# Expert loop: scatter and gather products in float32r, gather with the permutation stationary

## The edit

The scatter multiplies the permutation with a float32r head (osb) and a residual (osl) of the item's output, two products per block; VectorE computes osl. The gather of the next item's tokens is split: in blocks 2 and 3 the permutation is stationary and the head and residual of the normalised tokens (xrh, xrl, kept in the space of xTh and xTl) are moved in 512-column products; ScalarE copies the gathered rows to xer, and four transposes per half, at the places where the gather products stood, give the transposed tile. xrh and xrl are computed once ahead of the loop. The first item's gather keeps its form. The counters per item go from 7 to 9.

```diff
--- before.py
+++ after.py
@@ -202,9 +202,11 @@
         sb("embed_space", [P, 3 * 512 + TB * D], where=mo)
         xeh = sb("xeh", [P, KD, P], F32R, where=mo)
         xel = sb("xel", [P, KD, P], F32R, where=mo)
-        Pm = sb("Pm", [P, TB, P], where=mo)
-        PmT = sb("PmT", [P, S], where=mo)
-        osb = sb("osb", [P, D], where=mo)
+        Pm = sb("Pm", [P, TB, P], F32R, where=mo)
+        PmT = sb("PmT", [P, S], F32R, where=mo)
+        osb = sb("osb", [P, D], F32R, where=mo)
+        osl = sb("osl", [P, D], F32R, where=mo)
+        xer = sb("xer", [P, D], where=mo)
         msg = sb("msg", [P, BANK], where=mo)
         hm = sb("hm", [P, 2, BANK], where=mo)
         hth = sb("hth", [P, 4, P], F32R, where=mo)
@@ -342,12 +344,18 @@
         t_ps = sem("t_ps")
         hth_done = sem("hth_done")
         ht_done = sem("ht_done")
+        osh_done = sem("osh_done")
         osb_done = sem("osb_done")
+        xrh_done = sem("xrh_done")
+        xrl_done = sem("xrl_done")
         y_out = sem("y_out")
         fin_done = sem("fin_done")
 
 
         HM0, HT0, OS0 = 2, 1, 1
+
+        xrh = xTh[:, :, :].rearrange("p k s -> p (k s)").rearrange("p (t d) -> p t d", t=TB)
+        xrl = xTl[:, :, :].rearrange("p k s -> p (k s)").rearrange("p (t d) -> p t d", t=TB)
 
         U_FFN0, U_PLE0, U_KV, U_FFN1 = 4, 8, 10, 14
 
@@ -791,6 +799,9 @@
                 .then_inc(pTh_done, 1)
             hi_to(C_MOE + 3)
 
+            act.wait_ge(pe_used, C_RT + 1)
+            for t in range(TB):
+                nc.scalar.activation(xrh[:, t, :], xn[:, t, :], ACT.Copy).then_inc(xrh_done, 1)
             for half in range(2):
                 act.wait_ge(m_ps, half + 1)
                 nc.scalar.activation(xeh[:, 4 * half:4 * half + 4, :],
@@ -803,9 +814,15 @@
                 c0 = nc.scalar.snap(i * EC)
                 uses = nc.scalar.snap(i * (16 * EC // RAW))
                 i7 = nc.scalar.snap(i * 7)
+                i9 = nc.scalar.snap(i * 9)
+
+                def slot_rows(half):
+                    act.wait_ge(m_ps, i9 + (2 + 5 + half + 1))
+                    nc.scalar.activation(xer[:, BANK * half:BANK * (half + 1)], ps[:, 7, :], ACT.Copy)\
+                        .then_inc(m_ev, 1)
 
                 def gathered(half):
-                    act.wait_ge(m_ps, i7 + (2 + 5 + half + 1))
+                    act.wait_ge(m_ps, i9 + (2 + 7 + half + 1))
                     act.wait_ge(pe_used, c0 + (C_MOE + 6 * NJ - 4))
                     nc.scalar.activation(xeh[:, 4 * half:4 * half + 4, :],
                                          ps[:, 7, :].rearrange("p (a n) -> p a n", n=P), ACT.Copy)\
@@ -829,11 +846,13 @@
                         nc.scalar.activation(msg[:, :], ps[:, 2 * (j % 2), :], ACT.Silu).then_inc(msg_done, 1)
                     if c % 6 == 5 and c // 6 < NJ - 1:
                         hidden_T(c // 6)
+                    if c in (12, 18):
+                        slot_rows(c // 6 - 2)
                     if c == 6 * NJ - 5:
                         gathered(0)
                 act.wait_ge(pe_used, c0 + (C_MOE + EC))
                 nc.scalar.activation(osb[:, :], ps[:, 5:7, :].rearrange("p a n -> p (a n)"), ACT.Copy)\
-                    .then_inc(osb_done, 1)
+                    .then_inc(osh_done, 1)
 
             n_item = nc.scalar.snap(over + E)
             c1 = nc.scalar.snap(n_item * EC)
@@ -1185,8 +1204,9 @@
             lo_to(C_RT + 1)
             v.memset(posit[:, :, :], -1.0)
             link(v.memset(combo[:, :, :], 0.0))
-            v.memset(osb[:, :], 0.0).then_inc(osb_done, OS0)
-            v.memset(PmT[:, :], 0.0).then_inc(ht_done, HT0)
+            v.memset(osb[:, :].bitcast(F32), 0.0)
+            v.memset(osl[:, :].bitcast(F32), 0.0).then_inc(osb_done, OS0)
+            v.memset(PmT[:, :].bitcast(F32), 0.0).then_inc(ht_done, HT0)
             v.memset(hm[:, :, :], 0.0).then_inc(hm_done, HM0)
             lo_to(C_RT + 2)
             add_block(R_WO, C_WO + 3)
@@ -1273,6 +1293,11 @@
             dve.wait_ge(xeh_done, 2)
             tokens_lo(1, 6)
 
+            for t in range(TB):
+                dve.wait_ge(xrh_done, t + 1)
+                v.tensor_tensor(xrl[:, t, :], xn[:, t, :], xrh[:, t, :].bitcast(F32), ALU.subtract)\
+                    .then_inc(xrl_done, 1)
+
             dve.wait_ge(meta_done, 1)
             over = v.value_load(metai[0:1, 0:1], min_val=0, max_val=3)
 
@@ -1285,6 +1310,7 @@
             with dve.Fori(0, over + E) as i:
                 c0 = v.snap(i * EC)
                 i7 = v.snap(i * 7)
+                i9 = v.snap(i * 9)
 
                 def hidden_lo(j):
                     dve.wait_ge(hth_done, i7 + (j + 1))
@@ -1301,7 +1327,7 @@
                         gathered_lo(1)
                     split_lo(C_MOE + c + 3, shift=c0)
                     if c in (1, 3, 5, 7):
-                        dve.wait_ge(m_ps, i7 + (2 + c // 2 + 1))
+                        dve.wait_ge(m_ps, i9 + (2 + c // 2 + 1))
                         add_scatter(c // 2, i).then_inc(m_ev, 1)
                     if c == 3 or (c > 3 and c % 6 == 1):
                         j = 0 if c == 3 else c // 6
@@ -1309,7 +1335,7 @@
                         v.tensor_tensor(hm[:, j % 2, :], ps[:, 2 * (j % 2) + 1, :], msg[:, :], ALU.mult)\
                             .then_inc(hm_done, 1)
                     if c == 9:
-                        dve.wait_ge(m_ps, i7 + (2 + 4 + 1))
+                        dve.wait_ge(m_ps, i9 + (2 + 4 + 1))
                         v.tensor_copy(PmT[:, :], ps[:, 7, 0:S]).then_inc(m_ev, 1)
                         for t in range(TB):
                             last = v.tensor_scalar(Pm[:, t, :], iota, posit[:, t, bass.ds(i + 2, 1)], None, ALU.is_equal)
@@ -1318,8 +1344,11 @@
                         hidden_lo(c // 6)
                     if c == 6 * NJ - 5:
                         gathered_lo(0)
+                dve.wait_ge(osh_done, i + 1)
+                v.tensor_tensor(osl[:, :], ps[:, 5:7, :].rearrange("p a n -> p (a n)"), osb[:, :].bitcast(F32),
+                                ALU.subtract).then_inc(osb_done, 1)
             n_item = v.snap(over + E)
-            m0 = v.snap(n_item * 7)
+            m0 = v.snap(n_item * 9)
             for k in range(4):
                 dve.wait_ge(m_ps, m0 + (2 + k + 1))
                 add_scatter(k, n_item, 7 - k).then_inc(fin_scatter, 1)
@@ -1701,24 +1730,43 @@
                 for c in range(4):
                     for t in range(TB):
                         o = P * (4 * half + c)
-                        last = mm(ps[:, bank, P * c:P * c + P], xn[:, t, o:o + P], Pm[:, t, :], start=t == 0, stop=t == 1)
+                        last = mm(ps[:, bank, P * c:P * c + P], xn[:, t, o:o + P], Pm[:, t, :].bitcast(F32),
+                                  start=t == 0, stop=t == 1)
                 last.then_inc(m_ps, 1)
 
+            def gather_rows(half):
+
+                cs = slice(BANK * half, BANK * (half + 1))
+                for t in range(TB):
+                    mm(ps[:, 7, :], Pm[:, t, :], xrh[:, t, cs], start=t == 0, stop=False)
+                    last = mm(ps[:, 7, :], Pm[:, t, :], xrl[:, t, cs], start=False, stop=t == 1)
+                last.then_inc(m_ps, 1)
+
+            def gather_T(half):
+
+                for c in range(4):
+                    o = P * (4 * half + c)
+                    last = nc.tensor.transpose(ps[:, 7, P * c:P * c + P], xer[:, o:o + P], ident)
+                last.then_inc(m_ps, 1)
+
             def scatter(k, bank=7):
 
                 t, n = divmod(k, 2)
-                mm(ps[:, bank, :], PmT[:, P * t:P * t + P], osb[:, BANK * n:BANK * (n + 1)], start=True, stop=True)\
-                    .then_inc(m_ps, 1)
+                cs = slice(BANK * n, BANK * (n + 1))
+                mm(ps[:, bank, :], PmT[:, P * t:P * t + P], osb[:, cs], start=True, stop=False)
+                mm(ps[:, bank, :], PmT[:, P * t:P * t + P], osl[:, cs], start=False, stop=True).then_inc(m_ps, 1)
 
             pe.wait_ge(p_ready, 1)
             gather(0)
             gather(1, 6)
             pe.wait_ge(pTl_done, 2)
+            pe.wait_ge(xrl_done, 2)
             pe.wait_ge(meta_done, 1)
             over = nc.tensor.value_load(metai[0:1, 0:1], min_val=0, max_val=3)
             with pe.Fori(0, over + E) as i:
                 c0 = nc.tensor.snap(i * EC)
                 i7 = nc.tensor.snap(i * 7)
+                i9 = nc.tensor.snap(i * 9)
 
                 def gate_up(c, j, half):
 
@@ -1751,7 +1799,7 @@
                                            j == 0 and f == 0, j == NJ - 1 and f == 3)
                         last.then_inc(pe_used, 1)
 
-                pe.wait_ge(m_ev, i7 + 2)
+                pe.wait_ge(m_ev, i9 + 2)
                 c = 0
                 for j in range(NJ):
                     pe.wait_ge(hm_done, i7 + (HM0 + j - 1))
@@ -1760,36 +1808,41 @@
                     if j < 2:
                         if j == 0:
```

(25 more changed lines are left out.)

## The program it belongs to

```python
def moe_ffn(x, w_router, w_gu, w_down):
    logits = (x @ w_router).astype(jnp.float32)
    top_val, top_idx = lax.top_k(logits, TOP_K)          # 2 of 8 experts
    top_w = jax.nn.softmax(top_val, axis=-1)
    combine = jnp.sum(jax.nn.one_hot(top_idx, N_EXPERTS, dtype=jnp.float32) * top_w[..., None], axis=-2)
    combine = combine.astype(x.dtype)
    y = jnp.zeros_like(x)
    for e in range(N_EXPERTS):
        y = y + combine[..., e:e + 1] * swiglu(x, w_gu[e], w_down[e])   # w_gu 1024 x 7168, w_down 3584 x 1024
    return y
```

## Where the time went without the edit

| | before |
|---|---|
| time, median of 3 runs (range) | 1670.56 us (1670.34 to 1673.68) |
| span of the profiled execution | 1668.8 us |
| TensorE matmuls busy | 1576.9 us (94%) |
| VectorE busy | 1236.9 us (74%) |
| ScalarE busy | 1038.8 us (62%) |
| chain that ended last, share of TensorE | 84% |
| chain, share of VectorE / ScalarE | 9% / 3% |

### Profiler output for the unedited kernel

One profiled execution on the slowest core, in us unless ns is written; L12 is line 12 of the kernel. 1 busy time (PEld: TensorE's weight loads), 2 busy tenths in 40 slices (PEclk: granted clock), 3 DMA queues, 4 the chain that ended last, 5 costly groups with the idle time before them and its releaser, 6 DMA issues.

```text
span 1668.8 us, 21770 instructions
## 1 busy us (share of the span) xinstructions
PE 1576.9 (94%) x8257; PEld 1323.9 (79%) x8257; DVE 1236.9 (74%) x962; ACT 1038.8 (62%) x940; POOL 15.0 (1%) x27
## 2 busy tenths in 40 slices
PE   5999999989867899999999999999999999999997
PEld 5879999879767678878878878877877877887875
DVE  5774444467458578888888878878878878878884
ACT  4753434365356357777676677776776767767763
POOL 1000000000000000000000000000000000000000
PEclk8989999999889999999999999999999999999999
DMA  9459555455301369999989989989989989989950
GB/s 320 157 103 290 194 177 181 173 184 173 107 1 51 133 229 364 346 321 356 368 305 351 366 313 345 366 318 342 364 316 343 364 316 345 365 314 343 366 220 26
DMA packets 207516, 442.96 MB, mean 265 GB/s; under 512 B 9115, under 2 KB 53243, under 8 KB 207468
## 3 DMA queue, kind: packets, MB, share of 16 engines
q1 hardware_dynamic: 204492, 431.41, 73.0%
q0 software_dynamic: 2688, 10.10, 2.9%
q10 hardware_dynamic: 288, 0.79, 0.2%
HBM read 438.07 MB, written 4.19 MB: 265 GB/s over the span
## 4 chain that ended last, share of the span: by engine, by line
PE 84%; DVE 9%; ACT 3%; issue 2%; DMA 1%; SPq 0%; DVEq 0%; ACTq 0%
PE ps L1342 21%; PE ps L1344 21%; PE ps L1343 21%; PE ps L1371 4%; PE ps L1372 4%; PE ps L1373 4%; DVE wlo L863 2%; PE ps L1710 2%; ACT whi L525 2%; PE ps L1737 1%; PE ps L1704 1%; DMA raw<-in_rg_w_in_dram 1%; DVE xTl L905 1%; PE ps L1442 1%; DVE Ssb L1157 1%
## 5 line engine op out<-in xcount | busy, mean ns | idle before, releaser
L863 DVE TENSOR_TENSOR wlo<-raw,whi 128x2048 fp32r<-128x2048 f32 x409 | 932.2, 2282 | 312.0 <-ACT whi L525 310.9
L525 ACT ACTIVATE whi<-raw 128x2048 fp32r<-128x2048 f32 x409 | 779.5, 1908 | 429.9 <-PE ps L1344 318.9
L1342 PE MATMUL ps<-whi,xeh 128*128 128x512 f32 x896 | 365.7, 408 | 1.6 <-DVE xel L1239 1.6
L1344 PE MATMUL ps<-whi,xel 128*128 128x512 f32 x896 | 354.2, 395 | 0.0
L1343 PE MATMUL ps<-wlo,xeh 128*128 128x512 f32 x896 | 354.1, 395 | 0.0
L1342 PEld LDWEIGHTS ps<-whi,xeh 128*128 128x128 f32 x896 | 168.5, 188 | 42.8 <-issue 5.6
L1343 PEld LDWEIGHTS ps<-wlo,xeh 128*128 128x128 f32 x896 | 168.6, 188 | 41.1 <-issue 3.8
L1344 PEld LDWEIGHTS ps<-whi,xel 128*128 128x128 f32 x896 | 168.5, 188 | 40.8
L1371 PE MATMUL ps<-xTh,whi 128*128 128x256 f32 x608 | 175.1, 288 | 13.3 <-DVE xTl L905 13.0
L1342 PE MATMUL ps<-whi,hth 128*128 128x512 f32 x448 | 181.1, 404 | 4.7 <-DVE htl L1291 4.7
L1344 PE MATMUL ps<-whi,htl 128*128 128x512 f32 x448 | 177.2, 396 | 0.0
(11 more groups left out here) (279 smaller groups left out, 1507.2 us busy)
## 6 DMA issues: line engine op xcount, KB each, us to landing
raw<-in_moe_w_gu_dram SPq DMA_DIRECT2D x224, 1024.0 KB, 5.1
raw<-in_moe_w_down_dram SPq DMA_DIRECT2D x112, 1024.0 KB, 4.9
raw<-in_ffn_w_gu_dram SPq DMA_DIRECT2D x24, 1024.0 KB, 5.2
raw<-in_ffn_w_down_dram SPq DMA_DIRECT2D x12, 1024.0 KB, 4.9
raw<-in_rg_w_in_dram SPq DMA_DIRECT2D x8, 1024.0 KB, 12.3
raw<-in_ple_w_gate_dram SPq DMA_DIRECT2D x8, 1024.0 KB, 4.8
raw<-in_rg_w_out_dram SPq DMA_DIRECT2D x4, 1024.0 KB, 9.2
raw<-in_nsa_w_q_dram SPq DMA_DIRECT2D x4, 1024.0 KB, 5.4
```

The source lines that it names most:

```text
L525: nc.scalar.activation(whi[:, n % SPL, 0:width], raw[:, n % RAW, 0:width], ACT.Copy)\
L863: v.tensor_tensor(wlo[:, n % SPL, 0:width], raw[:, n % RAW, 0:width], whi[:, n % SPL, 0:width].bitcast(F32), ALU.subtract).then_inc(lo_don ...
L1342: mm(to, sh, mh_, start=start, stop=False)
L1344: return mm(to, sl, mh_, start=False, stop=stop)
```

## A guess before measuring

TensorE was taken to pace the expert loop at 128.76 us per item. About -0.85 us per item (-6.8 for eight), +2.3 ahead and +2 at the end summed to -2.5 us: 1668.0 us, range 1663.5 to 1672.5.

## Measured

Change in run time: +0.57%.

| | before | after |
|---|---|---|
| time, median (range) | 1670.45 us (1669.71 to 1678.39), 8 runs | 1683.12 us (1677.92 to 1689.25), 8 runs |
| span of the profiled execution | 1668.8 us | 1681.6 us |
| mean granted TensorE clock, profiled execution | 0.975 | 0.964 |
| first gather starts at | 582.15 us | 586.89 us |
| from there to the loop's first product | 8.24 us | 11.50 us |

The changed kernel is slower: the ratio is 1.0057, 95% interval 1.0042 to 1.0072, or about 9.5 us. (The two medians lie 12.7 us apart, a quotient of 1.0076, which is above that interval; on either figure the kernel is slower, and what follows goes by the ratio.) The rows "from there" are read from one profiled execution of each kernel; the first gather is the gather of the first item, and a down product is dated by the start of its first matmul.

What follows compares the result with a forecast made beforehand.

Steps and rivals of the forecast that it cites:

- The scatter saves 1.5 us per item: Scatter, four blocks per item: two float32r products at 0.48 us replace one fp32 product at 0.86 us, saving 1.5 us.
- The gather costs 0.55 us per item: Gather: transposes in the last hidden-column block save 1.35 us per item; two row gathers in earlier blocks add 1.9 us.
- The other half of the gather saves nothing: At the item's end TensorE waits for htl anyway; no saving, the wait only grows from 0.58 to about 1.9 us.
- One wait of 2.3 us ahead of the loop: Once, ahead of the expert loop, TensorE waits for two token residuals of 1,024 columns: +2.3 us.
- 2 us behind the loop: Once, at the end, osl delays the last scatters, whose shorter products return part: +2 us.
- The way to the other side: Longer TensorE idle stretches lower its clock or residual's wait is 0.5 us longer per item: about 1673.5 us; slowdown chance 0.12.

## Review

### Why the prediction was wrong

The prediction was 1668.0 us, 2.5 us less than before; measured were 1683.12 us, a loss of 9.5 us by the ratio. The main cause is that the change lengthened TensorE's idle stretches in and around the expert loop, and behind them the granted clock fell to its lower level. With those stretches filled by dummy products, and nothing else altered, the changed kernel went from a ratio of 1.0057 to one of 0.9986 to the kernel before, each with its own runs of that kernel: about 11.9 us. In the traces, behind the first item's gather, it is 9.9 us.

The trace of the changed kernel is 8.1 us longer there than that of the kernel before. The runs split this into two parts. Work and waits alone come to about -3.5 us: -7.8 in the loop, +3.3 for the wait ahead of it, +1.0 behind it. The stretches at half clock come to about +11.6 us: 2.0 at the loop's start, 1.54 behind each of five item ends, and 1.9 behind the loop.

Step by step:

- **The scatter saves 1.5 us per item (two float32r products for one fp32 product, four times), less 0.1 us of wait for the residual.** Right: with the scatter's half of the change alone an item takes 127.29 us instead of 128.76, 1.47 us less.
- **The gather costs 0.55 us per item** (1.35 us saved in the last block, where transposes take the place of products, and 1.9 us added for the row gathers in blocks 2 and 3). Right: with the gather's half alone an item with the clock held takes 129.26 us, 0.50 us more than before.
- **The other half of the gather saves nothing, since TensorE waits at the item's end for htl, the residual of the hidden tile, in any case; the wait "only grows to about 1.9 us".** The wait measured 1.93 us (0.58 us before), and the down product behind it does start at the same point. But this is the step that failed: the sum took the longer idle time as free. Behind five of eight item ends the products ran at 0.43 us instead of 0.23, which costs 1.54 us each (items of 129.34 us beside 127.80). With six small dummy products in the gap all items took 127.8 us. Over the loop the saving of 0.95 us per item was spent again by four of these falls and by the slow products at the loop's start: 1024.81 us from its first product to the last item's down product, against 1024.42 us before.
- **One wait of 2.3 us ahead of the loop, for the residuals of the tokens.** Mis-sized: 3.3 us, and 2.0 us more for ten products at half clock. The two subtractions took 1.22 us each, as booked, but the wait for them stands ahead of the loop's entry, 1.35 us which had been hidden. With the wait moved into the loop the stretch from the first gather to the loop's first product took 8.15 us, as before the change (8.24), instead of 11.50, and the ratio fell from 1.0057 to 1.0021.
- **2 us behind the loop, where the last scatter waits for its residual.** The work was below that: from the last item's down product to the end it took 53.99 us before, 54.97 with all gaps filled, 58.4 as changed. The other 3.4 us are half clock, 1.54 of them behind the last item's gap and the rest behind the 5.55 us of idle time before the scatter.
- **The way to the other side.** The prediction named it, that longer idle stretches lower the clock, but gave it 5.5 us together with a second cost, an outcome of 1673.5 us, and 0.12 to any slowdown over 0.2%; the sum had no term for it. It cost some 11.6 us by the split above, of which filling the gaps took away 9.9.

One thing these runs do not separate. In front of the gap the change also put transposes in the place of products, and the dummy products both filled the gap and added products there. Whether the length of the gap alone lowers the clock, or also what stands in front of it, is not shown.

In the two profiled executions another 4.7 us arise ahead of the first gather, in stages that the change leaves as they are (582.15 and 586.89 us); they too have stretches at half clock, which fall elsewhere in the two traces, for example 126 to 130 us in the changed kernel alone. Three more kernels have the changed kernel's code ahead of that point: with the item ends filled it was reached at 586.94 us, with the wait moved into the loop at 586.44, with all gaps filled at 584.53. The scatter's half alone reached it at 582.44 and the gather's half alone at 582.93. Each is a single profile. So the four kernels with the whole change are all later than the three without it, but they also differ among themselves by 2.4 us. Whether the change moves this part, or executions differ by it, stays open; the 9.9 us above do not contain it.

"TensorE: Matmul & The Clock Gate" in the Trainium skill, section "HAM oscillation — how this bites in real kernels", describes a loop that waits behind its products and pays for the clock again in each turn. The traces here agree in kind, at 1.54 us for a turn that paid, but not every turn paid: five of eight did.

### What to carry to other kernels

Work of TensorE that stands in a wait can be worth more than the time it seems to waste: before it is moved or shortened, ask how long the engine is then idle, and price the products behind the gap at the lower clock (here 0.43 us instead of 0.23, some eight of them). A change of two halves should be priced by halves: the scatter's half alone was worth 0.52% (ratio 0.9948), while the gather's half alone lost 0.67% (ratio 1.0067). By its trace about 7.3 us of that loss are work and a wait, and would stay with the clock held. A wait put ahead of a loop also uncovers the loop's entry, here 1.35 us; put it at the first use.

### What the runs showed of the hardware

- An idle stretch of 1.93 us was enough for the granted clock to fall, but not each time: behind 5 of 8 item ends in the changed kernel, 6 of 8 with the residuals' wait moved, 1 of 8 with the gather's half alone, each counted in one profiled execution. Behind gaps of 0.58 to 0.60 us it fell in none of 32 (before, the scatter's half, the two filled kernels). What decides between equal gaps of 1.93 us stays open here.
- Behind these item ends it fell 0.2 to 1.4 us after TensorE had started again, and stayed low for about 3.4 us though TensorE was busy (clock 0.54 over 978.0 to 981.4 us).
- Longer gaps: behind one of 3.00 us, ahead of the fp32 scatter behind the loop, the clock held in the kernel before and fell with the gather's half alone. Behind gaps of 5.0 to 5.6 us, ahead of the loop and behind it, it was low in all seven cases.
- Two float32r products of 512 columns took 0.47 us where one fp32 product of the same shape took 0.86 us.
